# Feed-forward loop: two x low parts behind additions on VectorE, one y low part ahead of the weight sums on GpSimd

### Which function is being tuned?

```python
gu = rmsnorm(x, norm_ffn[i]) @ w_ffn_in[i]     # 1024 -> 2 * 2816
g, u = jnp.split(gu, 2, axis=-1)
x = x + (jax.nn.silu(g) * u) @ w_ffn_out[i]    # 2816 -> 1024
```

### What was edited?

On GpSimd, in the odd chunk, `yl(m, 0)` moves ahead of the three operations of `w_sums(c + 1)`. On VectorE, in the even chunk, `x_lo_(n, 3)` moves from between the additions of groups 5 and 6 to behind `c22`, and `x_lo_(n, 4)` from ahead of the additions of group 9 to behind those of group 11. No operation is added or removed.

```diff
@@ GpSimd, odd
                     ys(m, 1)
                     wl(c + 1, 0, 0)
+                    yl(m, 0)
                     w_sums(c + 1)
-                    yl(m, 0)
                     wl(c + 1, 0, 1)
                     wl(c + 1, 0, 2)
@@ VectorE, even
                     u2(c)
                     if n is not None:
-                        add(n, range(4, 6))
-                        x_lo_(n, 3)
-                        add(n, range(6, 8))
+                        add(n, range(4, 8))
                     u3(c)
                     if n is not None:
                         add(n, range(8, 9))
                     c22(c)
                     if n is not None:
+                        x_lo_(n, 3)
+                        add(n, range(9, 12))
                         x_lo_(n, 4)
-                        add(n, range(9, 13))
+                        add(n, range(12, 13))
                     c21(c)
                     mA(c, 0)
```

### Where does the old version spend its time?

One profiled execution on the slowest core, in us unless ns is written; L12 is line 12 of the kernel. 1 busy time (PEld: TensorE's weight loads), 2 busy tenths in 40 slices (PEclk: granted clock), 3 DMA queues, 4 the chain that ended last, 5 costly groups with the idle time before them and its releaser, 6 DMA issues.

```text
span 2822.3 us, 47762 instructions
## 1 busy us (share of the span) xinstructions
PE 2561.0 (91%) x17040; PEld 2289.4 (81%) x17040; DVE 1704.3 (60%) x2842; ACT 940.0 (33%) x1786; POOL 1495.3 (53%) x1100
## 2 busy tenths in 40 slices
PE   5889999999599999999997888888769999999998
PEld 5669999998488888888886777767568888888887
DVE  4343544435537777777774343565546777777776
ACT  4431122211522232223236332444542323322321
POOL 5003332233578888888865000100268888888783
PEclk8899999999799999999998899999889999999999
DMA  4221012110021111111121231101011111111111
GB/s 138 63 61 53 25 45 54 46 46 8 17 64 46 45 45 50 54 49 52 45 68 35 66 90 23 23 23 42 16 38 44 54 45 45 51 48 48 48 45 73
DMA packets 191819, 136.27 MB, mean 48 GB/s; under 512 B 19632, under 2 KB 175472, under 8 KB 191664
## 3 DMA queue, kind: packets, MB, share of 16 engines
q1 hardware_dynamic: 187536, 130.40, 15.8%
q10 hardware_dynamic: 4160, 4.19, 0.5%
HBM read 125.32 MB, written 11.27 MB: 48 GB/s over the span
## 4 chain that ended last, share of the span: by engine, by line
PE 37%; POOL 32%; issue 16%; ACT 5%; DVE 5%; PEld 2%; POOLq 1%; DMA 0%; SPq 0%; PEldq 0%; ACTq 0%; DVEq 0%
PE ps L2113 14%; POOL w_in_lo L1330 11%; PE ps L2151 7%; POOL y_pair_lo L1330 5%; POOL x_pair_sum L1330 4%; POOL w_out_raw L1330 3%; POOL w_in_sum L1330 3%; PE ps L2478 3%; POOL w_raw L1330 3%; PE ps L2580 2%; POOL y_pair_sum L1330 2%; PE ps L2321 1%; PE ps L2351 1%; PE ps L2332 1%; POOL w_lo L779 1%
## 5 line engine op out<-in xcount | busy, mean ns | idle before, releaser
L1499 DVE TENSOR_TENSOR x<-x,ps 128x512 f32<-128x512 f32 (+1 forms) x1126 | 724.4, 680 | 210.4 <-PE ps L2175 134.9
L779 POOL TENSOR_TENSOR w_lo<-w_raw,w_hi 128x1024 fp32r<-128x1024 f32 x62 | 148.1, 2396 | 795.7 <-ACT w_hi L775 795.7
L2580 PE MATMUL ps<-h_blocks_hi,w_in_hi 128*128 128x264 f32 x2464 | 520.7, 286 | 25.9 <-POOL h_blocks_lo L1316 24.2
L2580 PE MATMUL ps<-h_blocks_hi,w_in_lo 128*128 128x264 f32 x2464 | 520.3, 286 | 0.0
L2580 PE MATMUL ps<-h_blocks_lo,w_in_hi 128*128 128x264 f32 x2464 | 519.5, 285 | 0.0
L2580 PEld LDWEIGHTS ps<-h_blocks_hi,w_in_hi 128*128 128x128 f32 x2464 | 398.5, 189 | 48.1 <-POOL h_blocks_lo L1316 24.4
L2580 PEld LDWEIGHTS ps<-h_blocks_hi,w_in_lo 128*128 128x128 f32 x2464 | 397.1, 189 | 17.9
L2580 PEld LDWEIGHTS ps<-h_blocks_lo,w_in_hi 128*128 128x128 f32 x2464 | 397.1, 189 | 17.2
L1330 POOL TENSOR_TENSOR w_in_lo<-w_raw,w_in_hi 128x512 fp32r<-128x512 f32 x220 | 303.7, 1381 | 150.3 <-ACT w_in_hi L803 150.3
L2175 PE MATMUL ps<-y_pair_hi,x_pair_hi 128*128 128x512 f32 x560 | 228.9, 409 | 48.0 <-DVE x L1499 34.1
L2113 PE MATMUL ps<-hT_hi,w_hi 128*128 128x352 f32 x864 | 208.2, 342 | 20.2 <-POOL w_lo L779 19.6
(11 more groups left out here) (300 smaller groups left out, 4749.3 us busy)
## 6 DMA issues: line engine op xcount, KB each, us to landing
w_raw<-in_w_ffn_in_dram SPq DMA_DIRECT2D x176, 256.0 KB, 3.0
w_out_raw<-in_w_ffn_out_dram SPq DMA_DIRECT2D x88, 256.0 KB, 2.8
w_raw<-in_w_in_hgrn_dram SPq DMA_DIRECT2D x52, 256.0 KB, 4.7
w_raw<-in_w_out_dram SPq DMA_DIRECT2D x32, 256.0 KB, 3.9
w_raw<-in_w_in_swa_dram SPq DMA_DIRECT2D x24, 256.0 KB, 4.1
x<-in_x_prompt_dram SPq DMA_DIRECT2D x8, 512.0 KB, 9.7
w_raw<-in_w_mem_kv_dram SPq DMA_DIRECT2D x16, 256.0 KB, 5.1
cache<-in_cache_mem_k_dram SPq DMA_DIRECT2D x4, 1024.0 KB, 7.2
```

The source lines that it names most:

```text
L779: nc.gpsimd.tensor_tensor(slot(1, s), raw[:, z, :], slot(0, s).bitcast(F32), ALU.subtract).then_inc(w_lo, 1)
L1499: return V_.tensor_tensor(out, a, b, op)
L2580: ins = mmul(ps[:, b + g, 0:QT], w_in[a][r][:, P * k:P * k + P], hx[v][:, 4 * op + k, QT * g:QT * g + QT], start=q < IN_NEW and k == 0 and ...
```

### How long did it take before?

| | |
|---|---|
| Median of 3 runs | 2829.27 us (2825.72 to 2832.22) |
| Profiled execution | 2824.06 us, span 2822.3 us |
| TensorE matmul busy | 2561.0 us, 91% of the span |
| VectorE busy | 1704.3 us, 60% |
| GpSimd busy | 1495.3 us, 53% |
| ScalarE busy | 940.0 us, 33% |
| In 920 to 1225 us (first feed-forward loop), per 61 us | TensorE 59.27, GpSimd 50.65, VectorE 46.34, ScalarE 18.51 us |
| Granted TensorE clock in that stretch | 1.00 |

### What did the forecast say?

TensorE was taken to set the pace, with only its waits to win: 46 us saved against 58 to 78 us of new waits, a net loss of 12 to 32 us, giving 2849 us, range 2824 to 2872.

### Did it help?

Run time went up by 1.9%.

| | before | after |
|---|---|---|
| Median | 2827.87 us (2825.72 to 2832.22, 4 runs) | 2881.61 us (2878.17 to 2883.28, 4 runs) |
| Ratio, 95% interval | | 1.0186 (1.0169 to 1.0204): 1.9% slower |
| Span of the profiled execution | 2822.3 us | 2881.1 us |
| TensorE matmul busy | 2561.0 us | 2591.5 us |
| VectorE, GpSimd, ScalarE busy | 1704.3, 1495.3, 940.0 us | 1716.3, 1492.5, 936.0 us |

The kernel lost 53.7 us. The number of matmuls is the same (17,040), yet they are busy 30 us longer.

The account below looks back on a forecast made before the run.

Parts of the forecast that it names:

- the direction: Whole kernel: slower by over 0.2% given a chance of 0.72, with a net loss of 12 to 32 us.
- the saving at group 8: TensorE's feed-forward loop: additions put ahead of x low part 3 on VectorE remove the 1.77 us wait.
- the chain: From ScalarE's gate through weight splits, weight sums and a y sum to y low part 4, ending 12.0 us after gate start.
- new waiting at group 17: TensorE: gate 4.4 to 5.4 us later, against 1.5 us of slack, adds 2.9 to 3.9 us in each of 20 iterations.
- The other outcome that the forecast named: GpSimd and ScalarE close up, new wait under 1 us, some 30 us faster; faster by over 0.2% given 0.17.
- the 0.52 us wait at group 0: TensorE: the y low part, ready some 4 us earlier ahead of the weight sums, removes this wait.
- a net of 0.6 to 1.6 us: Loop iteration: 2.9 to 3.9 us of new TensorE wait against 2.29 us saved at groups 8 and 0.

### Why the prediction had the direction and not the size

**The main cause.** The kernel became 53.7 us slower because x low part 4, moved behind six additions on VectorE, holds ScalarE's gate, and the weight split for the next chunk stands behind that gate in ScalarE's queue. In the program the gate, which overwrites the gated values, waits for x low part 4, although that low part reads an x sum and not the gated values; whether a wait for an earlier step would do was not run. From the late gate a chain runs in order: first weight split, three weight sums, a y sum and its high part, second weight split, y low part 4. It takes 12 us and ends at TensorE, which now waits 1.55 us at the odd chunk's second input product and 1.33 us at pair group 17, in an iteration of 65 us. Moving x low part 4 alone took the kernel from 2827.6 to 2909.3 us. Keeping the whole change and only letting the first weight split go ahead of the gate took it to 2797.7 us, below the kernel before, with both waits gone. There the gate still started right behind x low part 4, and no wait of TensorE was left in the iteration but one at pair group 4 that has another cause (below). So the late gate and the late low part cost TensorE nothing by themselves; what queues behind them does.

**What was right: the direction, the saving at group 8 and the chain.** The forecast was that the additions ahead of x low part 3 remove 1.77 us at group 8, although the row of the weight load put that wait down to a y low part on GpSimd. That low part belongs to a later group, and VectorE was sitting before x low part 3 with the needed additions behind it; the row of the matmul behind that load, which the forecast does not show, names an addition on VectorE (1.55 us). With x low part 3 alone moved the kernel took 2797.8 us, 30 us less, and the wait was gone. The forecast of 2.9 to 3.9 us of new waiting at group 17, from a gate 4.4 to 5.4 us late and 1.5 us of slack, came out as 2.88 us, in part because small errors cancelled. On VectorE x low part 3, six additions and x low part 4 took 1.13, 3.80 and 0.69 us where x low part 4 alone had taken 1.79 us, so x low part 4 ended 3.8 us later, less than the forecast had. Against that, the saving of 0.43 us at group 11 was not counted and brought group 17 that much nearer, and the chain took 12.3 us for 12.0: 3.8 + 0.4 + 0.3 - 1.5 = 3.0 us. The other outcome that the forecast named, that this chain closes up and the wait stays under 1 us, did not come.

**What failed first: the lower clock behind the waits was no term of the sum.** The loss was priced as waiting time alone. Behind the two waits the granted clock fell from 1.00 to 0.50, that is from 2.4 to 1.2 GHz, for some 3 us, and the same matmuls took 1.5 us longer. With both x low parts moved and the y low part put back, iterations with equal waits lasted 65.94 us at a clock of 1.00 and 67.46 us where it fell, which prices the clock at 1.52 us. The Trainium skill, page "TensorE: Matmul & The Clock Gate", Part 1, says that the array's default state is the throttled one and that activity releases it; the windows here agree, with 1.00 from 1064 to 1068 us, 0.50 from 1070 to 1071 us behind the waits, and 1.00 again from 1073 us on, with matmuls running back to back in between.

**What failed second: the y low part ahead of the weight sums.** The forecast counted the 0.52 us wait at group 0 as won. It was won there and lost at group 4, which then waited 1.25 us. With the y low part between the last weight sum and the second weight low part, ScalarE had made the high part of the second weights meanwhile; with nothing between, GpSimd waits 0.74 us for it. All that follows on GpSimd is late by that: the x sum, x low part 2 on VectorE, the additions of group 2 behind it, and group 4, which needs group 2's bank. The sizes agree: 0.74 us late, and TensorE 0.52 us earlier without the wait at group 0, make 1.26 us against the 1.25 us measured. The reading of this chain is from the trace; that the move costs is measured: alone it took the kernel from 2827.6 to 2840.0 us, 12 us slower. The forecast followed the moved instruction to the group that it feeds, and not its successors to the next groups.

**The sum, put right.** Per iteration: 0.52 + 1.77 + 0.43 = 2.72 us saved; 1.55 + 1.33 us at the end of the chain, 1.25 us at group 4 and 1.52 us by the clock = 5.65 us added; net 2.9 us, against 3.01 us measured (65.24 to 68.25). Sixteen of the twenty iterations gain these 3.0 us, the first and the last of the two layers 0.8 to 2.5 us each: 55 us together, against 53.7 us between the medians. (The profiled executions differ by 58.8 us, 2822.3 to 2881.1; 3.0 of these lie ahead of the first of these iterations.) The forecast had a net of 0.6 to 1.6 us; the terms that it left out, 1.25 and 1.52 us, are larger than that, and the time came out above its upper bound of 2872 us.

### What carries over to other kernels?

When an instruction is moved later, ask what waits for it, and then what stands behind that waiter in its own queue: here an instruction that nobody needed early held one that everybody needed, and letting that one pass was worth 84 us. When a wait is put down to one releaser, compare the row of the weight load with the row of its matmul: here they named different engines, and a move of the one on VectorE removed the wait. When an instruction is moved earlier, look at whether it was covering a hand-over between two other engines where it stood. A new wait of TensorE is priced with the clock that is granted behind it, not by its length alone.

### What did the runs show of the hardware?

Waits of the same length do not always cost the same. With the y low part put back, the pair of waits of 1.55 and 1.32 us brought the clock to 0.50 in some iterations and left it at 1.00 in others, with 1.52 us between them; with x low part 4 alone moved, iterations of the same program lasted from 67.76 us (clock 1.00) to 70.47 us (clock 0.95). The waits of the kernel before (1.77, 0.52 and 0.43 us, farther apart from each other) and the single wait of 1.25 us never showed a clock under 1.00 in the iterations read. What decides it in an iteration stays open.
